# Layer norm mean of a convolution block from three pairwise sums, added on GpSimd, and two blocks

## The chip, the cores and the metric

One core of one Trainium2 chip runs one inference step of a small hybrid decoder. The metric is the device time of the kernel in microseconds (us), the median over several executions; lower is better. The profile is of one execution, and its times are counted from the start of its span.

## What is computed

The model has one convolution layer and one attention layer. The place in question is the token mixer of the convolution layer, cut from the reference:

```
def layer_norm(x, g, b):
    mu = jnp.mean(xf, axis=-1, keepdims=True)
    xc = xf - mu
    var = jnp.mean(xc * xc, axis=-1, keepdims=True)
    return xc * lax.rsqrt(var + EPS) * g + b

def conformer_conv_module(x, prev, w_glu, b_glu, w_dw, b_dw, ln_g, ln_b, w_out, b_out):
    a, g = jnp.split(x @ w_glu + b_glu, 2, axis=-1)
    u = a * jax.nn.sigmoid(g)
    u_ext = jnp.concatenate([prev, u], axis=1)
    c = depthwise_causal_conv(u_ext, w_dw) + b_dw          # 31 taps
    c = jax.nn.silu(layer_norm(c, ln_g, ln_b))
    return c @ w_out + b_out, u_ext[:, -(CONV_A_WIDTH - 1):]
```

There are 1024 prompt tokens and 32 sample tokens (8 sequences of 4), 1056 in all, and 1024 features. After this module come a gated feed-forward layer, the keys and values, the attention over a paged cache of 4096 positions, and a second feed-forward layer; the change touches none of them.

## The kernel before

Activations lie feature-major: 8 blocks (`KB`) of 128 features on the partitions, 1056 tokens along the free axis. `mT[:, k, :]` holds the convolution of block k, `xh` and `xl` the two parts of an activation that a product multiplies (a value is split into a rounded high part and the rest), `whi` and `wlo` those of a weight tile. The 1056 tokens are split in two halves of `CN` = 528 columns; a product of one half is made in two chunks of `CW2` = 264 columns.

The program is written out by hand for five engine queues (SP issues most loads, then TensorE, ScalarE, VectorE, GpSimd), each in the order of its own list, with semaphores between them. Nothing reorders it.

In the gated linear unit (`glu_pe`, `glu_act`, `glu_dve`, `glu_pool`) block m is made of a gate and a value product; ScalarE evacuates them, VectorE multiplies them into `u`, and the 31 taps are shared out: VectorE makes pairs of taps with its `SCALAR_TENSOR_TENSOR` (`tap_into`, L949), TensorE the rest from shifted copies (`taps`, L763). The three last VectorE instructions of a block (L974, L977, L978) finish `mT[:, m]` and raise `g_cv`. The last block (7) is made half by half and its convolution on TensorE alone (`last_taps_pe`, L710); ScalarE copies it out (`last_out`, L724, semaphore `g_c7`).

The layer norm is also made half by half:

- `ln_pe_mean` (L1003 to L1025) makes the mean over features, spread over all partitions, as a matmul of each convolution block with the constant matrix `mean1` (1/1024 everywhere). The eight blocks add up in PSUM; each block is two matmuls of 264 columns (the trace has two records for each). For half 0 it runs right behind the last taps of half 0, in the order 0 to 5, 7, 6. For half 1, blocks 0 to 6 run behind the squares of half 0, and block 7 some 20 us later, behind the first two output products.
- `ln_dve_centre` (L1071) subtracts the mean on VectorE; ScalarE squares (L1046) into the tiles `sq`, VectorE adds the squares in pairs (L1062), and `ln_pe_squares` (L1037) makes their mean on TensorE.
- root on ScalarE (L1056), reciprocal on VectorE (L1080), scaling on VectorE (L1092), SiLU and rounding on ScalarE (L1101, L1104), the low part on VectorE (L1088).

On TensorE the list around it is: taps of block 6 (L763), rows of the state (L649, L651), last taps of half 0 (L710), mean of half 0 (L1019), the value product of the last block for half 1 (`last_product(1, 1)`, L620), squares of half 0 (L1037), seven blocks of the mean of half 1 (L1019), rows of the state (`states(KB - 1)`, L649, L651), last taps of half 1 (L710), and the first two output products (`out_first_pair`, L1287).

On ScalarE, `states_out(KB - 1)` (L818, L819) stands ahead of the SiLU of half 0 (L1101) and waits for TensorE's `states(KB - 1)`.

GpSimd issues DMAs here: half of the shifted copies (`shifts`, L579, and `last_shifts`, L588, eight DMAs each) and the stores of the state rows (`states_stored`, L902 and L904). `last_shifts(pool, h, 1)` waits for `u` of block 7, half h (`last_u`, L992 and L994 on VectorE). The tiles `sq` lie over `xl`, which the products of the last block read.

Of the kernel before, what the change touches and what calls it, by code (L numbers as in the profile page):

```python
# [17 lines left out]
ALU = mybir.AluOpType  # L18
# [5 lines left out]
KB = D // P  # L24
# [14 lines left out]
CN = T // 2  # L39
# [4 lines left out]
CW2 = CN // 2  # L44
# [19 lines left out]
def yoco_step(nc, ins, outs):  # L64
# [16 lines left out]
    def at(name, shape, dt, offset):  # L81
        return nc.alloc_sbuf_tensor_at(name, shape, dt, offset=offset)

    def tiny(name, shape, dt=F32):
        n = 4
        for s in shape[1:]:
            n *= s
        t = at(name, shape, dt, small[0])
        small[0] += (n + 31) // 32 * 32
        return t  # L90
# [4 lines left out]
    mT = at("mT", [P, KB, T], F32, AR_AT + 16 * ROW)  # L95
# [113 lines left out]
    sq = [at(f"sq{k}", [P, T], F32, AR_AT + (8 + k) * ROW) for k in range(KB)]  # L209
# [27 lines left out]
    mean1 = tiny("mean1", [P, P])  # L237
# [21 lines left out]
    with ExitStack() as ctx:  # L259
        PS = ctx.enter_context(nc.psum_tensor("PS", [P, 8, 512], F32))  # L260

        def sem(name):
            return ctx.enter_context(nc.semaphore(name))

        ld_x = [sem(f"x_landed{t}") for t in range(TT + 1)]
# [6 lines left out]
        w_hi, w_lo, w_used = sem("weights_hi_made"), sem("weights_lo_made"), sem("weights_used")  # L272
# [8 lines left out]
        g_sig, g_ev, g_u, g_win, g_dg, g_tap, g_cin, g_cv, g_tr, g_tre, g_dve, g_out, g_of, g_ut = (sem(f"glu_{x}") for x in (  # L281
            "sigmoid", "value_copied", "u", "window_states", "diagonals", "tap_sums", "tap_sums_copied", "conv", "state_transposed",
            "state_read", "vector_step", "state_stored", "state_buffer_free", "state_gathered"))
        g_z, g_wz, g_fa, g_sd = (sem(f"glu_{x}") for x in ("neighbours_added", "paired_taps", "first_taps", "samples_summed"))
        g_sh, g_shp, g_wr = sem("glu_shifted_landed"), sem("glu_shifted_landed_pool"), sem("glu_quad_taps_read")
        g_h0, g_s7, g_s7p, g_c7 = (sem(f"glu_last_{x}") for x in ("first_half_product", "shifted_landed", "shifted_landed_pool", "conv"))
# [62 lines left out]
        def load_tile(sp, t, b, src, nb):  # L349
            if t >= RAWS:  # L350
                sp.wait_ge(w_used, t)
            sp.dma_start(raw[t % RAWS][:, 0:nb, :], src).then_inc(w_raw[t % RAWS], 16)

        def cols(w, n, k0=0, nb=KB):
            return w[k0 * P:(k0 + nb) * P, ds(n * P, P)].rearrange("(k p) n -> p k n", p=P)
# [194 lines left out]

        OUT_EARLY = 3

        def glu_sp(sp):
            def weights(t):
                if t < 2 * KB:
                    load_tile(sp, t, t % RING, cols(w_glu, (1 - t % 2) * KB + t // 2), KB)
                else:
                    load_tile(sp, t, t % RING, cols(A["conv_w_out"][0], t - 2 * KB), KB)

            for t in range(2, 5):  # L560
                weights(t)
            for m in range(KB - 1):
                shifts(sp, m, 0)
                for t in (2 * m + 5, 2 * m + 6):
                    if t <= 2 * KB:
                        weights(t)
            last_shifts(sp, 0, 0)
            weights(2 * KB + 1)
            last_shifts(sp, 1, 0)
            weights(2 * KB + 2)  # L570

        def shifts(eng, m, part):

            eng.wait_ge(g_z, m + 1)
            if m >= 1:
                eng.wait_ge(g_tap, m)
            for s in (2 * part, 2 * part + 1):
                for g in range(4):
                    eng.dma_start(shifted[32 * s:32 * s + 32, g, :], pair_sums(m)[32 * g:32 * g + 32, s:s + ZW]).then_inc((g_sh, g_shp)[part], 16)  # L579

        def last_shifts(eng, h, part):

            eng.wait_ge(g_u, KB + h)
            w = HW[h] + 4 * TAP8 - 4
            for s in (2 * part, 2 * part + 1):
                for g in range(4):
                    n = w if s < QUAD - 1 else w - 4
                    eng.dma_start(shifted7[32 * s:32 * s + 32, 2 * g:2 * g + 2, h * CN:h * CN + n],  # L588
                                  bass.AP(u[(KB - 1) % 2], 32 * g * UP + h * CN + s, [(UP, 32), (HW[h], 2), (1, n)])).then_inc((g_s7, g_s7p)[part], 16)

        def glu_pe(pe):
# [97 lines left out]
            taps(KB - 2)  # L689
            states(KB - 2)  # L690
            last_taps_pe(pe, 0)
            ln_pe_mean(pe, 0, (0, 1, 2, 3, 4, 5, 7, 6))
            last_product(1, 1)
            ln_pe_squares(pe, 0, 0, KB)
            ln_pe_mean(pe, 1, range(0, KB - 1), False)
            states(KB - 1)
            last_taps_pe(pe, 1)

# [71 lines left out]
        def pair_sums(m):  # L770
            return mT[:, KB - 1, 520:520 + 527]
# [127 lines left out]
        def glu_pool(pool):  # L899
            def states_stored(m):  # L900
                pool.wait_ge(g_tre, m + 1)
                pool.dma_start(oc_p[0, 0][:, m * P:(m + 1) * P], ustg[0:ST, 0, :]).then_inc(g_out, 16)  # L902
                for j in range(2):
                    pool.dma_start(oc_s[0].rearrange("b s d -> (b s) d")[120 * j:120 * j + 120, m * P:(m + 1) * P],  # L904
                                   ustg[:, j + 1, :]).then_inc(g_out, 16)

            def buffer_free(m):
                pool.wait_ge(g_out, 48 * (m + 1))
                pool.sem_inc(g_of, 1)

            shifts(pool, 0, 1)
            for m in range(KB - 2):
                states_stored(m)
                shifts(pool, m + 1, 1)
                buffer_free(m)
            last_shifts(pool, 0, 1)
            states_stored(KB - 2)
            buffer_free(KB - 2)
            last_shifts(pool, 1, 1)
            states_stored(KB - 1)  # L920
            buffer_free(KB - 1)

# [77 lines left out]
        def conv_block(k, half):  # L1000
            return last_conv(0) if k == KB - 1 and half == 0 else mT[:, k, half * CN:half * CN + CN]

        def ln_pe_mean(pe, half, ks, last=True):  # L1003

            bank = (0, 6)[half]
            for k in ks:
                if k == 0 and half == 0:
                    pe.wait_ge(g_sig, KB + 1)
                if k == 0 and half == 1:
                    pe.wait_ge(g_cin, KB - 1)  # L1010
                    pe.wait_ge(g_tre, KB - 1)
                if k < KB - 1:
                    pe.wait_ge(g_cv, k + 1)
                else:
                    pe.wait_ge(g_c7, half + 1)
                if k == KB - 1 and half == 1:
                    pe.wait_ge(g_sd, KB)
                for c in range(2):
                    mm = nc.tensor.matmul(PS[:, bank + c, 0:CW2], mean1[:], conv_block(k, half)[:, CW2 * c:CW2 * c + CW2],  # L1019
                                          start=k == 0, stop=last and k == ks[-1])  # L1020
            if last:
                mm.then_inc(l_m, 1)
# [1855 lines left out]
```

## Time and profile before

| what | value |
|---|---|
| time, median of 3 runs | 3057.85 us (3056.93 to 3059.32) |
| time of the profiled execution | 3060.39 us |
| its span | 3058.6 us |
| TensorE busy | 3023.2 us (99%) |
| VectorE, ScalarE, GpSimd busy | 1909.6 us (62%), 1384.1 us (45%), 420.3 us (14%) |
| chain of waits that ended last | PE 86%, DVE 8%, ACT 2%, issue 2%, DMA 1% |
| mean granted TensorE clock | 0.997 of full |

The profiled execution's own time holds 1.8 us that lie outside its span. A busy share is an average over stages, and a matmul record's duration holds the time from its issue to its end while the next one already runs, so the rate of a row of matmuls is read from the starts of the groups, not from single durations. PE, DVE, ACT and POOL stand for TensorE, VectorE, ScalarE and GpSimd.

### The profile page before, as it was taken

What the parts mean: (1) busy time and instruction counts of PE and PEld (TensorE: products, weight loads), DVE (VectorE), ACT (ScalarE), POOL (GpSimd) and SP (SyncE); (2) the same over time, 40 slices, a digit from 0 to 9 for tenths busy, and PEclk for the clock granted to TensorE, in tenths of its full rate; (3) what the DMA queues carried; (4) which work ended last, traced back from release to release, by engine and by line L of the source; (5) the groups of instructions that cost most, each with busy time, mean ns of one, the idle gap of its engine ahead of it and who ended that gap; (6) DMA issues with size and microseconds to landing.
All of it is one profiled execution on the core that took longest, in us unless ns stands there. A gap on an engine that the chain in (4) does not pass through costs nothing.

```text
span 3058.6 us, 60172 instructions
## 1 busy us (share of the span) xinstructions
PE 3023.2 (99%) x23786; PEld 2603.9 (85%) x23786; DVE 1909.6 (62%) x2761; ACT 1384.1 (45%) x2363; POOL 420.3 (14%) x604
## 2 busy tenths in 40 slices
PE   8999999999999999999999999999999999999998
PEld 7887888888999998998677777777788888999998
DVE  6998677744655345533767777777567763565522
ACT  5344643333333333323777777777543333333322
POOL 0112000000000002221433334433100000000000
PEclk9999999999999999999999999999999999999999
DMA  4232233333332335546999999999633333333332
GB/s 131 72 86 78 83 91 98 98 104 121 107 93 85 95 107 184 186 152 214 356 391 390 390 394 391 398 396 385 232 90 96 97 95 115 110 108 91 89 108 85
DMA packets 483242, 534.48 MB, mean 175 GB/s; under 512 B 22241, under 2 KB 400474, under 8 KB 482888
## 3 DMA queue, kind: packets, MB, share of 16 engines
q1 hardware_dynamic: 467254, 482.90, 46.7%
q0 software_dynamic: 15616, 47.55, 4.7%
q8 instruction: 190, 3.11, 0.4%
q14 instruction: 90, 0.74, 0.1%
q10 hardware_dynamic: 92, 0.19, 0.0%
HBM read 486.84 MB, written 33.89 MB: 170 GB/s over the span
## 4 chain that ended last, share of the span: by engine, by line
PE 86%; DVE 8%; ACT 2%; issue 2%; DMA 1%; SPq 0%; DVEq 0%; ACTq 0%
PE PS L1146 59%; PE PS L2266 8%; PE PS L2302 4%; PE PS L2279 4%; DVE mT L949 4%; PE PS L2321 2%; PE PS L2340 2%; PE PS L2331 2%; DVE wlo L377 1%; PE PS L2288 1%; PE PS L666 1%; ACT whi L372 1%; PE PS L1797 1%; PE PS L710 0%; PE PS L1019 0%
## 5 line engine op out<-in xcount | busy, mean ns | idle before, releaser
L372 ACT CAST whi<-raw 128x1024 fp32r<-128x1024 f32 (+1 forms) x368 | 379.5, 1031 | 917.5 <-PE PS L1146 872.4
L377 DVE TENSOR_TENSOR wlo<-raw,whi 128x1024 fp32r<-128x1024 f32 (+1 forms) x368 | 442.3, 1202 | 557.6 <-ACT whi L372 544.3
L1146 PE MATMUL PS<-xfh,whi 128*128 128x512 f32 (+2 forms) x2240 | 618.8, 327 | 1.0 <-DVE wlo L377 0.9
L1146 PE MATMUL PS<-xfh,wlo 128*128 128x512 f32 (+2 forms) x2240 | 615.1, 326 | 0.0
L1146 PE MATMUL PS<-xfl,whi 128*128 128x512 f32 (+2 forms) x2240 | 613.4, 325 | 0.0
L1146 PEld LDWEIGHTS PS<-xfh,whi 128*128 128x128 f32 x2240 | 379.0, 188 | 35.5 <-issue 3.4
L1146 PEld LDWEIGHTS PS<-xfl,whi 128*128 128x128 f32 x2240 | 379.6, 188 | 32.4 <-issue 0.5
L1146 PEld LDWEIGHTS PS<-xfh,wlo 128*128 128x128 f32 x2240 | 378.5, 188 | 32.9
L2266 PE MATMUL PS<-ident,kr 128*128 128x128 f32 x2048 | 276.9, 276 | 2.5 <-ACT kt L2436 2.5
L2266 PEld LDWEIGHTS PS<-ident,kr 128*128 128x128 f32 x2048 | 225.5, 140 | 50.5 <-issue 49.4
L2523 DVE COPY kt<-PS 128x512 f32<-128x512 f32 x256 | 170.8, 678 | 117.4 <-PE PS L2266 114.3
L2192 POOL TENSOR_TENSOR wq<-beta,rem 128x128 f32<-128x128 f32 (+3 forms) x192 | 195.4, 1019 | 208.1 <-PE PS L2331 164.0
L1146 PE MATMUL PS<-pZ,whi 128*128 128x512 f32 x640 | 197.5, 390 | 0.0
L1601 DVE TENSOR_SCALAR cv<-gx,fT 128x512 f32<-128x512 f32 (+1 forms) x132 | 49.4, 402 | 196.7 <-issue 190.1
L1146 PE MATMUL PS<-pA,whi 128*128 128x272 f32 x1024 | 171.5, 289 | 0.0
L2436 ACT COPY kt<-PS 128x512 f32<-128x512 f32 x256 | 152.4, 596 | 41.7 <-PE PS L2266 40.8
L1758 POOL DMA_DIRECT2D ffn_output<-m_out x24 | 13.1, 544 | 1000.2 <-ACT m_out L1715 984.9
L1146 PEld LDWEIGHTS PS<-pA,whi 128*128 128x128 f32 x1024 | 145.1, 188 | 0.6 <-issue 0.5
L1605 DVE SCALAR_TENSOR_TENSOR cv<-gx,fT,cv 128x512 f32<-128x512 f32 (+1 forms) x264 | 142.4, 581 | 3.1
L1146 PEld LDWEIGHTS PS<-pZ,whi 128*128 128x128 f32 x640 | 120.1, 188 | 25.0
L1543 ACT ACTIVATE gel<-cv 128x512 f32<-128x512 f32 (+1 forms) x88 | 56.8, 645 | 183.5 <-DVEq L1612 183.4
L949 DVE SCALAR_TENSOR_TENSOR mT<-u,vec,mT 128x513 f32<-128x513 f32 (+1 forms) x203 | 135.9, 748 | 4.3 <-ACT mT L856 4.3
(379 smaller groups left out, 5440.6 us busy)
## 6 DMA issues: line engine op xcount, KB each, us to landing
kr<-in_cache_k SPq DMA_DIRECT2D x256, 512.0 KB, 6.8
vr<-in_cache_v SPq DMA_DIRECT2D x256, 512.0 KB, 6.6
raw<-in_ffn_w_gate SPq DMA_DIRECT2D x88, 512.0 KB, 3.7
raw<-in_ffn_w_up SPq DMA_DIRECT2D x88, 512.0 KB, 3.7
raw<-in_ffn_w_down SPq DMA_DIRECT2D x64, 512.0 KB, 4.0
raw<-in_ffn_w_down SPq DMA_DIRECT2D x32, 384.0 KB, 3.5
raw<-in_conv_w_glu SPq DMA_DIRECT2D x16, 512.0 KB, 4.0
raw<-in_conv_w_out SPq DMA_DIRECT2D x16, 512.0 KB, 4.1
```

The source lines that it names most:

```text
L372: nc.scalar.copy(whi[b][:, 0:blocks_of(t), :], raw[t % RAWS][:, 0:blocks_of(t), :]).then_inc(w_hi, 1)
L377: nc.vector.tensor_tensor(wlo[t % RAWS][:, 0:n, :], raw[t % RAWS][:, 0:n, :], whi[b][:, 0:n, :].bitcast(F32), ALU.subtract).then_inc(w_lo, 1)
L949: glu_then(nc.vector.scalar_tensor_tensor(out=d, in0=src, scalar=w, in1=d, op0=ALU.mult, op1=ALU.add))
L1146: mm = nc.tensor.matmul(PS[:, s + c, 0:c1 - c0], stationary(wt, t, kw + k), x(k0 + k)[:, c0:c1], start=start and k == 0 and wt is whi and ...
L1605: then(nc.vector.scalar_tensor_tensor(out=d, in0=win(j), scalar=tap, in1=s_, op0=ALU.mult, op1=ALU.add))
L2192: nc.gpsimd.tensor_tensor(wq[hh][:, 0:w], beta[hh][:, 0:w], rem[hh][:, c0 + 1:c0 + 1 + w], ALU.mult).then_inc(a_w, 1)
L2266: mm = nc.tensor.transpose(PS[:, bank, j * P:(j + 1) * P], kr[slot][:, a * P:(a + 1) * P], ident[:])
L2279: mm = nc.tensor.matmul(PS[32 * g:32 * g + 32, 2, :], qst[:, c // SEQ_CHUNKS, a, :], kt[:, a, :], start=e == 0, stop=e == 1, skip_group_ch ...
L2302: mm = nc.tensor.matmul(PS[32 * g:32 * g + 32, 3, 0:256], wT[c % 2][:, m, 32 * g:32 * g + 32], vr[slot][:, 256 * g:256 * g + 256], start=F ...
L2321: mm = nc.tensor.matmul(PS[:, 4 + hh, 0:w], q[pr % 2][r, i * P:(i + 1) * P], k[pr % 2][r, 512 * kc:512 * kc + w], start=n == 0, stop=n == ...
L2436: nc.scalar.copy(kt[:, 0:4, m * P:(m + 1) * P], PS[:, turn_bank("page", x, 0), :].rearrange("p (a s) -> p a s", a=4)).then_inc(s_ka, 1)
L2523: nc.vector.tensor_copy(kt[:, 4:8, m * P:(m + 1) * P], PS[:, turn_bank("page", x, 1), :].rearrange("p (a s) -> p a s", a=4)).then_inc(s_kd, 1)
```

## The change

GpSimd gets a new step, `blocks_paired(half)`: three additions of 528 columns that write block 0 + block 1 into the tile `sq[1]`, block 2 + block 3 into `sq[3]` and block 4 + block 5 into `sq[5]`, for that half's columns. `ln_pe_mean` then multiplies these three sums with `mean1` where it multiplied six blocks, and blocks 6 and 7 as before. The semaphore `block_pairs` counts the sums; it is one that the loading of the input has left at 16, hence `BLOCK_PAIRS_0`. TensorE waits for a sum by that count, no longer for the single blocks 0 to 5. The first call on GpSimd waits for the products of the last block's half 0 (they read the part of `xl` under the sums' columns), the second for those of half 1.

```
         OUT_EARLY = 3
 
+        block_pairs, BLOCK_PAIRS_0 = ld_x[3], 16
+
...
             last_taps_pe(pe, 0)
-            ln_pe_mean(pe, 0, (0, 1, 2, 3, 4, 5, 7, 6))
+            ln_pe_mean(pe, 0, (0, 2, 4, 7, 6))
             last_product(1, 1)
             ln_pe_squares(pe, 0, 0, KB)
-            ln_pe_mean(pe, 1, range(0, KB - 1), False)
+            ln_pe_mean(pe, 1, (0, 2, 4, 6), False)
             states(KB - 1)
             last_taps_pe(pe, 1)
...
+            def blocks_paired(half):
+
+                if half == 0:
+                    pool.wait_ge(g_h0, 2)
+                else:
+                    pool.wait_ge(w_used, 2 * KB + 2)
+                c = slice(half * CN, half * CN + CN)
+                for k in (0, 2, 4):
+                    pool.wait_ge(g_cv, k + 2)
+                    nc.gpsimd.tensor_tensor(sq[k + 1][:, c], mT[:, k, c], mT[:, k + 1, c], ALU.add).then_inc(block_pairs, 1)
+
             shifts(pool, 0, 1)
             for m in range(KB - 2):
                 states_stored(m)
                 shifts(pool, m + 1, 1)
                 buffer_free(m)
             last_shifts(pool, 0, 1)
+            blocks_paired(0)
             states_stored(KB - 2)
             buffer_free(KB - 2)
             last_shifts(pool, 1, 1)
+            blocks_paired(1)
             states_stored(KB - 1)
             buffer_free(KB - 1)
...
-                if k < KB - 1:
+                paired = k in (0, 2, 4)
+                if paired:
+                    pe.wait_ge(block_pairs, BLOCK_PAIRS_0 + 3 * half + k // 2 + 1)
+                elif k < KB - 1:
                     pe.wait_ge(g_cv, k + 1)
                 else:
                     pe.wait_ge(g_c7, half + 1)
                 if k == KB - 1 and half == 1:
                     pe.wait_ge(g_sd, KB)
                 for c in range(2):
-                    mm = nc.tensor.matmul(PS[:, bank + c, 0:CW2], mean1[:], conv_block(k, half)[:, CW2 * c:CW2 * c + CW2],
+                    block_ = sq[k + 1][:, half * CN:half * CN + CN] if paired else conv_block(k, half)
+                    mm = nc.tensor.matmul(PS[:, bank + c, 0:CW2], mean1[:], block_[:, CW2 * c:CW2 * c + CW2],
                                           start=k == 0, stop=last and k == ks[-1])
```

GpSimd's list around the two calls, in the changed kernel, where L590, L904 and L906 are the lines that were L588, L902 and L904, and the names behind `sq` are tile numbers:

```order
L590 DMA shifted_233<-u_57 32x2x292 x4
L590 DMA shifted_233<-u_57 32x2x288 x4
L922 TENSOR_TENSOR sq_201<-mT 128x528
L922 TENSOR_TENSOR sq_203<-mT 128x528
L922 TENSOR_TENSOR sq_205<-mT 128x528
L904 DMA out<-ustg 30x128
L906 DMA out<-ustg 120x128 x2
L590 DMA shifted_233<-u_57 32x2x276 x4
L590 DMA shifted_233<-u_57 32x2x272 x4
...
```

The second call follows the last of these rows in the same form, ahead of the last store of the state rows. Each call stands behind eight DMAs that GpSimd issues.

TensorE's list at the mean of half 1, before, from the last squares to the last taps:

```order
L1037 MATMUL PS<-sq_206,mean_242 128x264 x2
L1019 MATMUL PS<-mT,mean_242 128x264 x14
L649 MATMUL PS<-ident,ut 30x128
L651 MATMUL PS<-ident,ut 120x128 x2
L710 MATMUL PS<-shifted_233,quads_232 32x248 x64
```

and the same place now:

```order
L1056 MATMUL PS<-sq_206,mean_242 128x264 x2
L1038 MATMUL PS<-sq_201,mean_242 128x264 x2
L1038 MATMUL PS<-sq_203,mean_242 128x264 x2
L1038 MATMUL PS<-sq_205,mean_242 128x264 x2
L1038 MATMUL PS<-mT,mean_242 128x264 x2
L651 MATMUL PS<-ident,ut 30x128
L653 MATMUL PS<-ident,ut 120x128 x2
L712 MATMUL PS<-shifted_233,quads_232 32x248 x64
```

Of fourteen matmuls eight are left, six of them on sums that GpSimd makes; nothing else on the list has moved. For half 0, ten of sixteen are left in the same way.

## Rows read from the trace of the kernel before

**Rows 1.** The page: span, and the chain that ended last by engine.

```profile
span 3058.6 us, 60172 instructions
...
PE 86%; DVE 8%; ACT 2%; issue 2%; DMA 1%; SPq 0%; DVEq 0%; ACTq 0%
```

**Rows 2.** Chain of waits, 245 to 300 us, in order of time: start, us, what.

```profile
257.88 7.32 PE PS L1019 x32
265.19 5.84 PE PS L620 x48
271.04 3.82 PE PS L1037 x16
274.86 6.23 PE PS L1019 x28
...
281.42 6.83 PE PS L710 x128
288.25 7.85 PE PS L1287 x33
```

**Rows 3.** Timeline of TensorE, 225 to 322 us: start, us, engine, line, tiles [idle before].

```profile
238.96 0.51 PE L620 MATMUL PS<-xh,whi 128*128 128x264 f32 x2 [2.17 <-ACT sig L851]
...
240.69 0.64 PE L620 MATMUL PS<-xh,whi 128*128 128x264 f32 x2
241.13 0.64 PE L620 MATMUL PS<-xl,whi 128*128 128x264 f32 x2
...
257.81 5.61 PE L1019 MATMUL PS<-mT,mean 128*128 128x264 f32 x24
...
264.83 0.60 PE L620 MATMUL PS<-xh,whi 128*128 128x264 f32 x2
...
274.69 6.39 PE L1019 MATMUL PS<-mT,mean 128*128 128x264 f32 x28
280.93 0.27 PE L649 MATMUL PS<-ident,ut 128*30 128x128 f32 x1
```

**Rows 4.** Timeline of VectorE, 225 to 330 us.

```profile
241.40 16.69 DVE L949 SCALAR_TENSOR_TENSOR mT<-u,vec,mT 128x513 f32<-128x513 f32 x25
...
259.52 0.75 DVE L978 SCALAR_TENSOR_TENSOR mT<-mT,vec 128x512 f32<-128x512 f32 x1
260.18 1.22 DVE L377 TENSOR_TENSOR wlo<-raw,whi 128x1024 fp32r<-128x1024 f32 x1
265.23 2.54 DVE L1071 TENSOR_TENSOR mT<-mT,PS 128x528 f32<-128x528 f32 x4 [3.83 <-PE PS L1019]
...
272.84 0.18 DVE L994 TENSOR_TENSOR u<-val,sig 128x32 f32<-128x32 f32 x1
...
279.12 1.33 DVE L1092 TENSOR_TENSOR mT<-mT,scale_ln 128x528 f32<-128x528 f32 x2
```

**Rows 5.** Timeline of GpSimd, 225 to 322 us.

```profile
241.78 4.23 POOL L588 DMA_DIRECT2D shifted<-u  x8 [1.93 <-DVE u L992]
...
273.32 4.25 POOL L588 DMA_DIRECT2D shifted<-u  x8 [20.27 <-DVE u L994]
```

**Rows 6.** Timeline of GpSimd in the attention, 1475 to 1478 us.

```profile
1475.22 1.88 POOL L2192 TENSOR_TENSOR wq<-beta,rem 128x512 f32<-128x512 f32 x1
...
1477.43 1.09 POOL L2192 TENSOR_TENSOR wq<-beta,rem 128x512 f32<-128x512 f32 x1
```

**Rows 7.** Timeline of VectorE at the same place.

```profile
1473.65 2.56 DVE L2568 TENSOR_TENSOR_SCAN rem<-rest,rem,later 128x512 f32<-128x512 f32 x2 [0.36 <-ACT rest L2464]
```

**Rows 8.** Timeline of all engines, 1493 to 1500 us.

```profile
1493.31 2.37 POOL L2177 TENSOR_TENSOR k_low<-kp,k_high 128x1024 fp32r<-128x1024 f32 x1 [3.65 <-ACT k_high L2418]
...
1493.87 2.88 DVE L2534 TENSOR_TENSOR_SCAN rems<-rests,rems,zero 128x512 f32<-128x512 f32 x1
```

**Rows 9.** Stretches of 4 us: length, busy us of each engine, PEclk, DMA, GB/s.

```profile
240.00:244.00 4.00, 4.00 (x22) 4.00 (x21) 3.92 (x7) 0.00 (x0) 2.22 (x5) 0.57 0.62 166
244.00:248.00 4.00, 4.00 (x38) 2.94 (x40) 4.00 (x7) 0.00 (x0) 2.01 (x4) 1.00 0.79 235
```

## The prediction, made before the change was run

> **What bounds the kernel now.** First the page: the chain that ended last is 86% TensorE [rows 1], so what TensorE does not have to do, or has to wait for, counts where it is on that chain. Then the chain in the stretch of the change [rows 2]: the reader is to see that one TensorE group follows on the other there, mean of half 0 (L1019, 32 records), value product (L620), squares (L1037), mean of half 1 (L1019, 28 records), last taps (L710), output products (L1287), with no other engine between them. The mean of half 0 also releases VectorE, whose centring sat idle 3.83 us until it [rows 4], and the state rows behind the mean of half 1 release ScalarE's SiLU. So whoever moves the end of these two means moves the rest of the program by as much: behind them stand products that run back to back for 7.85 us, and then a chain that starts from their end. Then the timelines of the other engines, for what the new operation will meet: VectorE runs 25 tap instructions from 241.40 for 16.69 us, 0.67 us apart, and ends block 6 with L978 at 259.52 + 0.75 = 260.27 [rows 4]; GpSimd issues eight shifted copies from 241.78 to 246.0, and eight more from 273.32 to 277.57, each time right after `u` of block 7 is made [rows 5].
>
> **What is removed.** Three blocks of each mean, so 6 blocks of 2 matmuls. Seven blocks took 280.93 - 274.69 = 6.24 us [rows 3], 0.89 us each. That is 2.7 us a half, 5.4 us in all, the most that the change can give; 0.2% of the time, about what a measurement of this kernel can tell from no change, is 6.1 us. So even the whole gain would not stand out. What matters is whether it arrives.
>
> **What is added: six additions on GpSimd.** Its own addition-like instruction on 512 columns took 1.09 us undisturbed [rows 6]; for 528 columns I take 1.09 x 528 / 512 = 1.12 us, 3.4 us for three. The trace has no GpSimd addition beside the tap instructions, but it has one beside scans, which also read two operands from SBUF. The two scans of [rows 7] took 1.28 us each, so the second ran from 1474.93 to 1476.21; GpSimd's instruction, issued at 1475.22, took 1.88 us and ended at 1477.10, 0.89 after the scan [rows 6]: it waited and then ran. The other way round, a scan issued at 1493.87 beside GpSimd's 2.37 us instruction took 2.88 us in place of 1.28 [rows 8]. It lost 1.60 us; GpSimd had 1.81 us left, so it lost all of that but 0.2. They take turns, then. One addition that has just got its turn has 0.89 x 528 / 512 = 0.92 us left, and costs VectorE 0.72 us; three cost 2.2 us. The ends are 0 (if tap instructions do not meet GpSimd's reads) and 3 x 1.12 = 3.4 us (if the whole addition is lost). I take 2.2, from the nearest rows.
>
> The Trainium skill, "SBUF — State Buffer", section "Who interferes with whom", says that a VectorE instruction with two SBUF inputs and a GpSimd instruction that reads SBUF exclude each other, and that the later one is blocked until the other's whole instruction is over. By that rule VectorE would lose the whole 3.4 us; the rows here show the exclusion, with 0.2 us less a time.
>
> **Half 0.** GpSimd is free at 246.0; even at a turn of 0.67 + 1.12 us each the three sums are there by 251.4, and TensorE wants the first at 257.81 [rows 3]. They are covered by the last taps. TensorE does the three sums by 260.5 and block 7 by 261.4. Block 6 is what is late next: VectorE, held up for 2.2 us, ends it at 262.5. With 0.1 us of handing over and 0.89 us of matmul the mean ends at 263.5, where the next product started at 264.83. So 1.3 us of 2.7 arrive (with a loss of 0 on VectorE all 2.7, with 3.4 only 0.2). VectorE's weight split behind block 6 (1.22 us) ends at 263.7, just in time for the centring. The store of the state rows behind the additions has nobody waiting for it before half 1. All later steps up to the squares hang on this mean and move 1.3 us ahead.
>
> **Half 1.** Here nothing covers the additions. They stand behind the second eight copies, which wait for `u`. These now run from 272.0 to 276.3; the sums are there at 277.4 and 278.5. The third meets VectorE's scaling, L1092, which is due at 279.12 - 1.3 = 277.8 [rows 4], waits for the second addition and runs to about 279.0; the third sum is there 0.92 us later, at 279.9. TensorE has ended the squares at 274.69 - 1.3 = 273.4 and, where it went straight on with seven blocks before, now sits idle for 4.1 us. At full clock: 277.5 to 278.4, 278.6 to 279.5, 280.0 to 280.9, and block 6 to 281.8. Before, it ended at 280.93. The 1.3 us won in half 0 and the 2.7 us of half 1 are both gone, and 0.9 us more.
>
> **The clock after the gap.** After an idle time of 2.17 us at 238.96 [rows 3] the granted clock was 0.57 over the next 4 us stretch and full again in the one after [rows 9]: a mix of the levels 2.4 and 1.2 GHz, with 4 x 0.43 / 0.5 = 3.4 us at the lower. The rows of L620 show it directly: 0.44 us from group to group (240.69 to 241.13) against (271.04 - 265.19) / 24 = 0.24 us in the later product [rows 2]. The new gap is twice as long, so I count one such spell: 3.4 us at half speed are 1.7 us of work lost, of which about 0.7 us falls into the waits for the second and third sum. That leaves 1.0 us; its ends are 0 and 1.7.
>
> **Sum.** 0.9 + 1.0 = 1.9 us later at the last taps of half 1, and from there everything moves with them. The loading of the next weight tiles, started by the end of the products, and the stages behind it keep their distances. On the profiled execution that is 3060.39 + 1.9 = 3062.3; it stood 2.5 us above the median of the runs, and the change is put on the median: 3057.85 + 1.9, about **3059.8 us**. With the whole addition lost (the 3.4 us above) half 0 wins 0.2 instead of 1.3, every step of half 1 is 1.1 us later, and it would be 3060.9.
>
> **The rivals.**
> - *The additions cost VectorE nothing, and the clock stays up.* Half 0 wins 2.7; the copies then run from 270.6 to 274.9, the sums come at 276.0, 277.1 and 278.3, and the mean of half 1 ends at 280.1: 0.8 us ahead, **3057.0 us**. For it: no row shows a tap instruction beside an addition, and clocks at full are the rule in this trace. Against: the scans, and the drop after a shorter gap.
> - *GpSimd doesn't get its turn while VectorE's taps follow closely on each other.* Then the sums of half 0 come only after 258.1, by 261.5, or by about 263.0 with the wait for one VectorE instruction at each; the mean of half 0 ends at 265.8, 2.3 us later than forecast, and so does everything behind: **3062.0 us**. Against it: [rows 6, 7], where GpSimd came in after the scan that was running; but the taps are a closer row than the scans.
> - *The low clock stays.* Slower by more than 0.2% is reached if TensorE, after the 4.1 us gap and in the halting row of sums, runs at 1.2 GHz through the mean, the state rows and the last taps. From 277.5: four blocks of 1.78 us to 284.6, state rows 0.84 us, taps 13.7 us, so 299.1 where the products began at 288.2: 10.9 us later, **3068.7 us**. It decides from about 12 us at the lower level, since each costs half a microsecond, 0.7 us is hidden, and 0.9 us come on top: 0.9 - 0.7 + 12 / 2 = 6.2. Against it: one spell of 3.4 us in [rows 9].
> - *The change does what it says: all 5.4 us arrive.* It would need the sums of half 1 at 272; GpSimd issues copies until 274.9 in the best case. I give it next to nothing.
>
> **How the numbers follow.** Forecast 0.60, additions free 0.20, no turn 0.15, clock stays low 0.04, all of it 0.01. The likeliest is 3059.8. The runs before lie 1.2 us on either side of their middle; the range goes from 3057.0 - 1.2, about 3055.8, to 3062.0 + 1.5 = 3063.5, which leaves out the last two cases and some of the scatter. Within 0.2% (3051.7 to 3064.0) lie the first three cases: 0.92 with a little off for scatter; slower 0.06; faster 0.02.
>
> **What would show it.** In the changed profile: three GpSimd additions of 1.1 to 1.8 us from 246, between the tap instructions of VectorE, whose 25 then take about 19 us; block 6 ends near 262.5, and TensorE waits for it in the mean of half 0, for a bit over a microsecond. Then the squares end about a microsecond ahead, TensorE waits some 4 us for the first GpSimd sum, the granted clock falls once, and the last taps begin at about 283.3 instead of 281.35. The forecast is wrong if the taps stay at 0.67 us apart beside the additions, if the wait in half 1 is much under 4 us, or if the last taps begin ahead of 281.3; and the sum is wrong if the shift at the output products is not found again at the end of the span.

## The result, and the profile after

The changed kernel takes 3064.84 us (median of 14 runs, 3062.12 to 3066.33), the kernel before 3058.3 us beside it. The ratio is 1.0020 with a 95% interval of 1.0013 to 1.0027, so 4.0 to 8.3 us slower: the direction of the forecast (1.9 us), at more than three times its size and outside its range. Three executions on record were far slower than all others (7703.74, 5001.8 and 4648.52 us); the ratios leave them out, and no median here moves by more than 0.2 us without them. The profiled execution took 3064.34 us, with a span of 3062.6.

First the chain of waits of the changed kernel, 245 to 305 us (start, us, what), beside [rows 2]:

```profile
244.05 15.69 DVE mT L964 x18
...
263.23 2.13 PE PS L1038 x4
265.36 6.30 PE PS L622 x48
...
273.69 3.38 POOL shifted L590 x7
...
277.96 1.32 POOL sq L922
...
279.42 5.49 PE PS L1038 x16
...
285.23 6.83 PE PS L712 x128
292.06 7.84 PE PS L1306 x33
```

Where one TensorE group followed on the other, the chain now runs over VectorE's taps (L964 is the line that was L949) up to block 6, and in half 1 over GpSimd's copies and its first addition. TensorE's timeline (232 to 300 us) shows the two gaps in brackets:

```profile
256.39 2.94 PE L1038 MATMUL PS<-sq,mean 128*128 128x264 f32 x12
259.17 1.05 PE L1038 MATMUL PS<-xl,mean 128*128 128x264 f32 x4
263.23 2.13 PE L1038 MATMUL PS<-mT,mean 128*128 128x264 f32 x4 [3.00 <-DVE mT L993]
264.78 1.01 PE L622 MATMUL PS<-xh,whi 128*128 128x264 f32 x2
...
279.42 4.59 PE L1038 MATMUL PS<-sq,mean 128*128 128x264 f32 x12 [4.02 <-POOL sq L922]
283.85 1.05 PE L1038 MATMUL PS<-mT,mean 128*128 128x264 f32 x4
284.74 0.27 PE L651 MATMUL PS<-ident,ut 128*30 128x128 f32 x1
...
285.16 6.90 PE L712 MATMUL PS<-shifted,quads 128*32 128x248 f32 x128
291.99 0.50 PE L1306 MATMUL PS<-xh,whi 128*128 128x512 f32 x1
```

The last taps and the first output product of the kernel before, from its timeline (225 to 322 us), for comparison:

```profile
281.35 6.90 PE L710 MATMUL PS<-shifted,quads 128*32 128x248 f32 x128
288.18 0.50 PE L1287 MATMUL PS<-xh,whi 128*128 128x512 f32 x1
```

All 12 matmul records of the three sums of half 0 are done by about 259; then TensorE waits 3.00 us for block 6 (L993). In half 1 it waits 4.02 us for GpSimd. Why block 6 is late stands in VectorE's timeline, first the whole row of 25 taps and what follows (225 to 330 us):

```profile
239.98 21.01 DVE L964 SCALAR_TENSOR_TENSOR mT<-u,vec,mT 128x513 f32<-128x513 f32 x25
...
262.43 0.74 DVE L993 SCALAR_TENSOR_TENSOR mT<-mT,vec 128x512 f32<-128x512 f32 x1
...
279.65 3.31 DVE L1111 TENSOR_TENSOR mT<-mT,scale_ln 128x528 f32<-128x528 f32 x2
```

The row took 16.69 us before [rows 4]; it lost 4.32. A shorter window of the same view (244.7 to 245.5 us) shows that one tap lost it all:

```profile
243.96 5.08 DVE L964 SCALAR_TENSOR_TENSOR mT<-u,vec,mT 128x513 f32<-128x513 f32 x1
```

and GpSimd's timeline (225 to 325 us) what lay beside it:

```profile
240.36 4.23 POOL L590 DMA_DIRECT2D shifted<-u  x8 [1.92 <-DVE u L1007]
244.61 3.87 POOL L922 TENSOR_TENSOR sq<-mT 128x528 f32<-128x528 f32 x3
...
273.69 4.26 POOL L590 DMA_DIRECT2D shifted<-u  x8 [22.04 <-DVE u L1009]
277.96 3.80 POOL L922 TENSOR_TENSOR sq<-mT 128x528 f32<-128x528 f32 x3
```

The three additions ran from 244.61 to 248.48 without a break, 1.29 us each, and the tap that began at 243.96 ended at 249.04, 0.56 us after the last. No turns were taken here: the tap waited for all three, although by the records it had begun 0.65 us before the first of them (why it had to wait isn't shown). The stretches of 4 us (length, busy us of each engine, PEclk, DMA, GB/s) show the clock, a spell at the lower level (1.2 GHz) around the end of each gap:

```profile
260.00:264.00 4.00, 0.99 (x3) 0.67 (x3) 3.93 (x6) 0.00 (x0) 0.00 (x0) 0.85 0.00 0
264.00:268.00 4.00, 4.00 (x24) 3.69 (x23) 2.92 (x6) 1.87 (x4) 0.00 (x0) 0.72 0.00 0
268.00:272.00 4.00, 4.00 (x33) 3.93 (x33) 4.00 (x7) 2.21 (x5) 0.00 (x0) 1.00 0.00 0
...
276.00:280.00 4.00, 0.58 (x3) 0.52 (x4) 3.80 (x2) 1.93 (x4) 3.98 (x6) 0.99 0.84 224
280.00:284.00 4.00, 4.00 (x12) 3.12 (x11) 2.96 (x2) 0.00 (x0) 1.77 (x2) 0.59 0.45 135
284.00:288.00 4.00, 4.00 (x64) 2.58 (x66) 0.79 (x2) 2.67 (x6) 1.59 (x3) 1.00 0.09 23
```

**Where the time went.** The two executions do not reach this place at the same moment (the row of taps began at 241.40 before, at 239.98 after), so I measure from the beginning of that row. Half 0 is the stretch from there to the end of the squares of half 0 (where TensorE becomes free for the mean of half 1), half 1 the stretch from there to the first of the last taps.

| | before | after | difference | forecast |
|---|---|---|---|---|
| half 0 | 274.69 - 241.40 = 33.29 | 275.40 - 239.98 = 35.42 | +2.13 | -1.3 |
| half 1 | 281.35 - 274.69 = 6.66 | 285.16 - 275.40 = 9.76 | +3.10 | +3.2 |
| together | 39.95 | 45.18 | +5.23 | +1.9 |

(275.40 is 279.42 less the wait of 4.02.) The distance to the output products stays: 291.99 - 239.98 against 288.18 - 241.40 is +5.23 again. The spans differ by 4.0, since this execution came to the row 1.42 us earlier; the medians by 6.5.

### The profile page after: what moved, and what is told of

It is laid out like the page before. It is cut to its first block, busy times and chain, and to the rows that moved or that the text cites. A ratio compares the mean times of both kernels' runs of the same rounds, so it can differ in the third digit from the quotient of the medians.

```text
span 3062.6 us, 60132 instructions
## 1 busy us (share of the span) xinstructions
PE 3021.8 (99%) x23762; PEld 2600.7 (85%) x23762; DVE 1916.6 (63%) x2761; ACT 1384.3 (45%) x2363; POOL 427.9 (14%) x610
## 4 chain that ended last, share of the span: by engine, by line
PE 85%; DVE 9%; ACT 2%; issue 2%; DMA 2%; SPq 0%; POOL 0%; DVEq 0%; ACTq 0%
PE PS L1165 59%; PE PS L2285 8%; DVE mT L964 4%; PE PS L2321 4%; PE PS L2298 4%; PE PS L2340 2%; PE PS L2350 2%; PE PS L2359 2%; DVE wlo L377 1%; ACT whi L372 1%; PE PS L2307 1%; PE PS L668 1%; PE PS L1816 1%; DMA xtok<-in_x_prompt 0%; PE PS L1203 0%
## 5 line engine op out<-in xcount | busy, mean ns | idle before, releaser
L964 DVE SCALAR_TENSOR_TENSOR mT<-u,vec,mT 128x513 f32<-128x513 f32 (+1 forms) x203 | 140.3, 773 | 4.3 <-ACT mT L858 4.3
```

The lines of the kernel that those rows point to most:

```text
L964: glu_then(nc.vector.scalar_tensor_tensor(out=d, in0=src, scalar=w, in1=d, op0=ALU.mult, op1=ALU.add))
```

## The experiments

Each edit is against the changed kernel unless it says otherwise; `...` marks what is left out. "Half 0" and "half 1" are the stretches of the table above. Times are medians; the kernel before ran on the same chip each time.

| kernel | us | before | ratio, 95% interval |
|---|---|---|---|
| the change | 3064.84 | 3058.3 | 1.0020 (1.0013 to 1.0027) |
| half0_only | 3060.56 | 3059.1 | 1.0006 (0.9997 to 1.0015) |
| half1_only | 3063.01 | 3059.1 | 1.0013 (1.0004 to 1.0022) |
| half0_spaced | 3060.54 | 3059.1 | 1.0005 (0.9997 to 1.0014) |
| clock_kept | 3062.36 | 3059.1 | 1.0012 (1.0003 to 1.0021) |
| half1_early | 3058.08 | 3059.32 | 0.9997 (0.9988 to 1.0006) |
| half1_vector | 3057.65 | 3059.32 | 0.9995 (0.9986 to 1.0004) |
| both_halves_placed | 3056.91 | 3059.32 | 0.9995 (0.9986 to 1.0004) |
| four_sums_placed | 3055.89 | 3058.65 | 0.9992 (0.9983 to 1.0001) |

half0_released_by_pe (3060.95 us), half0_one_sum (3059.13) and half0_after_store (3058.66) ran once each, so their times decide nothing; they are read for their traces.

### Half 0 alone, half 1 alone

```
half0_only:
-            ln_pe_mean(pe, 1, (0, 2, 4, 6), False)
+            ln_pe_mean(pe, 1, range(0, KB - 1), False)
-            blocks_paired(1)
-                paired = k in (0, 2, 4)
+                paired = half == 0 and k in (0, 2, 4)
half1_only:
-            ln_pe_mean(pe, 0, (0, 2, 4, 7, 6))
+            ln_pe_mean(pe, 0, (0, 1, 2, 3, 4, 5, 7, 6))
-            blocks_paired(0)
-                paired = k in (0, 2, 4)
+                paired = half == 1 and k in (0, 2, 4)
...
```

> Only half 0 uses the three sums; half 1 is made of seven blocks as before. Theory (GpSimd keeps the shared operand path through all three additions, because each next one is ready): one VectorE tap instruction lasts about 5.1 us in place of 0.75, VectorE's 25 taps about 21.0 us, TensorE waits about 3 us for block 6, and the squares of half 0 end about 2.0 us later than before, measured from the start of the taps of block 6; nothing more is lost behind, so the time is about 2 us over the kernel before (+1 to +3). Rival (half 1 makes the whole loss, half 0 only shifts slack): within 0.5 us of the kernel before.

> Only half 1 uses the three sums; half 0 is made of eight blocks as before. Theory (the two losses add up): TensorE waits about 4 us for the first sum, the clock falls once, and the last taps begin 3.2 us later than before; the time is 3 us over the kernel before (+2 to +4.5), and this and the half 0 run together make the 5 to 6.5 us of the change. Rival (the late half 0 pushes half 1 into its gap): GpSimd's copies run earlier, the wait is under 3 us and the time is within 1 us of the kernel before.

TensorE's timeline in half0_only:

```profile
264.31 1.16 PE L1037 MATMUL PS<-mT,mean 128*128 128x264 f32 x4 [3.01 <-DVE mT L992]
...
274.98 6.39 PE L1037 MATMUL PS<-mT,mean 128*128 128x264 f32 x28
```

The wait is that of the change to a hundredth, and the row of taps, begun at 241.06, took 21.02 us. But half 0 was only 274.98 - 241.06 = 33.92 us, 0.63 over before, not 2.0: block 6 took 1.16 us here and 2.13 in the change, because in this execution the granted clock stayed at 1.00 behind the gap. So the late block 6 costs 0.6 us, and a spell of low clock another 1.5 in the executions in which it comes. The median, 1.5 us over before, lies between the two; its interval holds no change too.

TensorE in half1_only:

```profile
276.73 5.56 PE L1037 MATMUL PS<-sq,mean 128*128 128x264 f32 x12 [4.17 <-POOL sq L922]
...
283.44 6.90 PE L712 MATMUL PS<-shifted,quads 128*32 128x248 f32 x128
```

Half 1 takes 283.44 - (276.73 - 4.17) = 10.88 us, 4.2 over before; its four blocks ran at 1.2 GHz nearly throughout (granted clock 0.50 from 276 to 280, 0.74 from 280 to 284). With the median of +3.9 us the theory stands that half 1 loses by itself, and the losses add up: 1.5 + 3.9 = 5.4 of 6.5 us, within the intervals.

### Half 0 with the additions spaced out

```
half0_spaced, against half0_only:
...
+                    if m == KB - 2:
+                        taps_done[a] = glu_steps[0]
...
                     pool.wait_ge(g_cv, k + 2)
+                    pool.wait_ge(g_dve, taps_done[6 + 3 * k // 2])
```

> Half 0 only, and each of the three additions waits until three more VectorE taps are done, so that no addition is ready when the one before it ends. Theory (the path is kept only as long as GpSimd has a next addition ready): three taps are lengthened by about 0.7 to 1.0 us each, the 25 taps take 18.9 to 19.8 us, block 6 is 1.2 to 2.1 us earlier than in the half 0 run, the TensorE wait is 1 to 2 us, and the time is -1 to +1 us against the kernel before. Rival (each addition costs about 1.4 us wherever it stands): the 25 taps take 21 us again and the time is 2 us over the kernel before.

Neither came. VectorE's row of taps was untouched (16.66 us), and GpSimd's first addition lasted over 12 us (VectorE's timeline in two pieces; then the view of GpSimd's line, durations min/median/max in ns):

```profile
239.91 16.66 DVE L965 SCALAR_TENSOR_TENSOR mT<-u,vec,mT 128x513 f32<-128x513 f32 x25
```

```profile
256.61 0.75 DVE L992 SCALAR_TENSOR_TENSOR mT<-PS,vec,mT 128x512 f32<-128x512 f32 x1
...
258.20 1.78 DVE L996 SCALAR_TENSOR_TENSOR mT<-mT,vec 128x512 f32<-128x512 f32 x1
```

```profile
L924 POOL TENSOR_TENSOR sq<-mT x3: 1741/1743/12249, 245.5 to 259.4; 128x528 f32<-128x528 f32 x3
```

The first addition was issued at 245.48 and ended at 257.73. It sat through 16 more taps and got in only when the row was over, where the next VectorE instruction has one operand in PSUM (L992). From there on they did take turns: the second and third addition 1.74 us each, L996 1.78 in place of 0.75. TensorE waited 3.04 us, for the sum this time; 1.5 us of that is only that it came to the mean sooner after the beginning of the row (257.88 - 3.04 - 239.91 = 14.93 against 256.39 - 239.98 = 16.41 in the change; the granted clock was 1.00 from 236 to 248 us here). Half 0 came out 273.64 - 239.91 = 33.73, 0.44 over before. The "path" of the expectations is whatever the two engines keep each other from; the traces show the exclusion, not what lies behind it. So the theory is half right at best. VectorE, too, can keep the other engine out for a whole row; but behind the row VectorE's instructions came in between two additions, although the next addition was ready.

### When does GpSimd get in? Two releases, and one addition

```
half0_released_by_pe, against half0_only:
                     pool.wait_ge(g_h0, 2)
+                    pool.wait_ge(g_tap, KB - 1)
half0_after_store, against half0_only:
-            blocks_paired(0)
             states_stored(KB - 2)
+            blocks_paired(0)
half0_one_sum, against half0_only:
-            ln_pe_mean(pe, 0, (0, 2, 4, 7, 6))
+            ln_pe_mean(pe, 0, (0, 2, 3, 4, 5, 7, 6))
-                for k in (0, 2, 4):
+                for k in (0,):
...
```

> Half 0 only, the three additions back to back as in the change, but released by TensorE's taps of block 6 (some 4 us later) and not right behind GpSimd's DMA issues. Theory (whoever has the path keeps it as long as the next instruction of its queue is ready): released in the middle of VectorE's taps, the first addition waits until VectorE's row of taps ends or is broken, as in the spaced run: it lasts about 7 us or more, the taps take 16.7 us in all, and TensorE waits for the first sum. Rival (GpSimd always gets its turn after the tap that is running): one tap of about 5 us, 25 taps in 21 us, as in the change.

> Half 0 only, the three additions behind GpSimd's store of the state rows, so again right behind DMA issues of its own, with no wait between, but about 7 us later. Theory (behind its own DMA issues GpSimd gets in between two taps): one tap of about 5 us, 25 taps in 21 us, and the sums are there by 257. Rival (the wait before the additions plays no part, whoever comes into the row of taps later waits for its end): the first addition lasts until VectorE's row of taps ends, the taps take 16.7 us, and TensorE waits for the first sum until about 258.5.

> Half 0 only, with one GpSimd addition (blocks 0+1) right behind the DMA issues in place of three. Theory (VectorE loses the whole row of additions, once): one tap lasts about 0.75 + 1.3 + 0.4 = 2.4 us, the 25 taps 18.4 us, and TensorE waits less than 0.5 us for block 6. Rival (a fixed loss at the change of hands): the 25 taps take over 20 us.

GpSimd's line in the first and in the second of them:

```profile
L923 POOL TENSOR_TENSOR sq<-mT x3: 1742/1746/8920, 249.4 to 260.0; 128x528 f32<-128x528 f32 x3
```

```profile
L922 POOL TENSOR_TENSOR sq<-mT x3: 1742/1742/6205, 250.2 to 258.1; 128x528 f32<-128x528 f32 x3
```

In both the first addition waited to the end of the row of taps, 8.9 and 6.2 us, and the taps took 16.70 and 16.69 us, as the theory of the first run had it. VectorE behind the row, in the second of them:

```profile
256.06 0.89 DVE L991 TENSOR_TENSOR mT<-mT 128x512 f32<-128x512 f32 x1
256.87 1.79 DVE L992 SCALAR_TENSOR_TENSOR mT<-mT,vec 128x512 f32<-128x512 f32 x1
258.58 2.31 DVE L377 TENSOR_TENSOR wlo<-raw,whi 128x1024 fp32r<-128x1024 f32 x1
```

Here, too, they took turns: these took 0.69, 0.75 and 1.22 us before, and the second and third addition 1.74 in place of 1.29, though all three additions stood ready one behind the other. Where the first addition ran without a wait (1.31 to 1.34 us, in the change, half0_only, half1_only and clock_kept), GpSimd kept the path for all of them; where the first had had to wait, in three runs, the rest took turns. "Whoever has the path keeps it while its next instruction is ready" thus doesn't cover all runs, and what decides isn't shown.

That the additions stand right behind GpSimd's own DMA issues is thus not what lets them in; my theory for the run half0_after_store fell. What the cases in which GpSimd got in have in common is the moment: 4.6 us after the row began (245.68 - 241.06, 244.61 - 239.98), a few hundredths ahead of the eighth tap. It was also so in clock_kept and in half0_one_sum. In the three others it was issued in the middle of a tap (5.57, 8.95 and 11.64 us after the row began). Whether the phase against the taps decides is open; it wasn't tried.

With one addition, a tap of 2.54 us (VectorE, 244.9 to 245.0 us):

```profile
244.98 2.54 DVE L963 SCALAR_TENSOR_TENSOR mT<-u,vec,mT 128x513 f32<-128x513 f32 x1
```

One costs 2.54 - 0.75 = 1.79 us, three cost 5.08 - 0.75 = 4.33: 1.27 for each more, and 0.5 once. The 25 taps took 18.50 us, as expected (18.4), and TensorE did not wait for block 6. Half 0 took 273.42 - 241.00 = 32.42 us, 0.87 under before: in this execution the one block that was saved came through whole.

### The clock kept up in the gaps

```
+                if half == 0 and k == 6:
+                    for _ in range(6):
+                        nc.tensor.matmul(PS[:, 2, 0:CW2], mean1[:], mT[:, 0, 0:CW2], start=True, stop=True)
+                if half == 1 and k == 0:
+                    pe.wait_ge(l_xc, KB)
+                    for _ in range(8):
+                        nc.tensor.matmul(PS[:, 1, 0:CW2], mean1[:], mT[:, 6, CN:CN + CW2], start=True, stop=True)
```

> The whole change, with matmuls on other data in the two gaps of TensorE (6 of 264 columns ahead of block 6 in half 0, 8 ahead of the first sum in half 1, into PSUM banks that are free; their results are used by nobody), so that it does not sit idle. Theory (part of the loss is the lower clock behind the gaps): the granted clock stays at full from 260 to 285 us, block 6 and the product behind it lose 1.3 us less, the four blocks of half 1 take about 3.9 in place of 5.3 us, and the time is about 2.5 to 3 us under the change, 3.5 to 4 over the kernel before. Rival (the waits alone make the loss): within 0.7 us of the change.

TensorE's timeline, and the stretches of 4 us:

```profile
263.98 1.69 PE L1045 MATMUL PS<-mT,mean 128*128 128x264 f32 x4 [1.87 <-DVE mT L993]
...
276.15 3.72 PE L1033 MATMUL PS<-mT,mean 128*128 128x264 f32 x16
280.24 3.67 PE L1045 MATMUL PS<-sq,mean 128*128 128x264 f32 x12 [0.36 <-POOL sq L922]
...
285.05 6.90 PE L712 MATMUL PS<-shifted,quads 128*32 128x248 f32 x128
```

```profile
264.00:268.00 4.00, 4.00 (x16) 3.67 (x17) 3.35 (x5) 1.55 (x3) 0.00 (x0) 0.57 0.00 0
...
280.00:284.00 4.00, 3.57 (x14) 2.45 (x15) 3.85 (x3) 0.00 (x0) 2.69 (x3) 1.00 0.63 183
```

In half 1 it worked: no low clock (1.00 from 280 to 284), and half 1 took 285.05 - 276.15 = 8.90 us, 0.86 less than in the change and 2.24 more than before, which is what the wait alone costs. In half 0 the six matmuls were too few in this execution, in which TensorE came to the mean 1.5 us sooner than in the change (255.61 - 240.72 = 14.89 us after the row began): 1.87 us of idle time were left, the clock fell to 0.57 all the same, and half 0 took 276.15 - 240.72 = 35.43 us, as in the change. The time, 3.3 us over the kernel before, is some 3 us under the change's distance, as expected; but the intervals of the two ratios overlap, and the trace accounts for 0.86 us of it only.

### Half 1 with the sums made early

The tiles are new, where the shifted copies of block 6 lay; half 0 is as before the change.

```
half1_early, against half1_only:
+        pair_tiles = [at(f"pair{j}", [P, CN], F32, TB_AT + 2 * ROW + 4 * CN * j) for j in range(3)]
...
+                pool.wait_ge(g_tap, KB - 1)
+                pool.wait_ge(w_lo, 2 * KB + 3)
...
-                    nc.gpsimd.tensor_tensor(sq[k + 1][:, c], mT[:, k, c], mT[:, k + 1, c], ALU.add).then_inc(block_pairs, 1)
+                    nc.gpsimd.tensor_tensor(pair_tiles[k // 2][:], mT[:, k, c], mT[:, k + 1, c], ALU.add).then_inc(block_pairs, 1)
...
+            blocks_paired(1)
             last_shifts(pool, 1, 1)
-            blocks_paired(1)
half1_vector, against half1_early:
-            blocks_paired(1)
...
             split_lo(dve, 2 * KB, 0)
+            dve.wait_ge(g_tap, KB - 1)
+            for k in (0, 2, 4):
+                nc.vector.tensor_tensor(pair_tiles[k // 2][:], mT[:, k, CN:T], mT[:, k + 1, CN:T], ALU.add).then_inc(block_pairs, 1)
```

> Half 1 only. GpSimd makes the same three sums, but into three tiles that are free by then (where the shifted copies of block 6 lay), ahead of its second eight copies, as soon as VectorE has split the weights behind block 6 and sits idle until the mean of half 0. Theory (half 1 loses only because the sums stand behind the copies): the sums are ready 8 us before TensorE wants them, it does not wait for them, the clock stays at full, VectorE loses nothing, and the last taps begin 2.7 us earlier than before, measured from the end of the squares: the time is 2.7 us under the kernel before (-3.5 to -1.5). Rival (the shared path costs VectorE wherever the additions stand): the centring behind them is late by up to 3.9 us, and the time is 0 to 2 us over the kernel before.

> Half 1 only, the three sums made by VectorE in its idle time before the mean of half 0, into the same free tiles; GpSimd adds nothing. Theory: three additions of 0.7 us fit into the 3.8 us that VectorE waits there, nothing else moves, and the time is 2.7 us under the kernel before (-3.5 to -1.5), the same as with GpSimd in that place. Rival (it is GpSimd as such, and not the place, that loses): this is at least 1.5 us faster than GpSimd's additions in the same place.

GpSimd and TensorE in half1_early:

```profile
260.56 3.90 POOL L920 TENSOR_TENSOR pair<-mT 128x528 f32<-128x528 f32 x3 [10.02 <-DVE wlo L377]
```

```profile
272.19 2.83 PE L1035 MATMUL PS<-pair,mean 128*128 128x264 f32 x12
...
277.90 6.90 PE L713 MATMUL PS<-shifted,quads 128*32 128x248 f32 x128 [1.67 <-DMA shifted<-u]
```

The sums are there long before 272.19, nothing waits for them, the clock stays up. But the gain is cut: half 1 takes 277.90 - 272.19 = 5.71 us, 0.95 under before and not 2.7, because the last taps now wait 1.67 us for the shifted copies to land, which had landed in the shadow of the longer mean. With VectorE's additions it is the same: 1.57 us of that wait, half 1 5.63. So it is the place of GpSimd's additions that loses in half 1, not GpSimd. The medians are 1.2 and 1.7 us under before, short of the 2.7 that was expected, with intervals that hold no change.

### Both halves, placed

```
both_halves_placed, against half1_early:
-            ln_pe_mean(pe, 0, (0, 1, 2, 3, 4, 5, 7, 6))
+            ln_pe_mean(pe, 0, (0, 2, 4, 5, 7, 6))
...
+                    if a in (6, 8) and m == KB - 2:
+                        dve.wait_ge(g_h0, 2)
+                        k = a - 6
+                        nc.vector.tensor_tensor(sq[k + 1][:, 0:CN], mT[:, k, 0:CN], mT[:, k + 1, 0:CN], ALU.add).then_inc(block_pairs, 1)
four_sums_placed, against both_halves_placed:
-            ln_pe_mean(pe, 1, (0, 2, 4, 6), False)
+            ln_pe_mean(pe, 1, (0, 2, 4, 5, 6), False)
-                for k in (0, 2, 4):
+                for k in (0, 2):
...
```

> Half 0: VectorE adds blocks 0+1 and 2+3 between its taps, TensorE multiplies two sums and blocks 4, 5, 7, 6. Half 1: GpSimd's three sums in VectorE's idle time, as in the run half1_early. Theory: the two additions delay block 6 by 1.3 us, which TensorE does not feel because block 6 stands last; the mean of half 0 ends 1.8 us earlier, that of half 1 another 2.7; the third addition of GpSimd may hold up VectorE's first pairing of squares by up to 0.7 us. The time is about 4 us under the kernel before (-5 to -2.5). Rival (block 6 is what half 0 waits for): half 0 gains nothing, and the time is that of the run half1_early.

> As both_halves_placed, but GpSimd makes two sums for half 1 and not three. Theory (in half 1 what ends last is now the landing of the shifted copies, so the third sum gains nothing, and its addition only holds up VectorE's first pairing of squares): that pairing takes 0.70 us again in place of 1.37, u of block 7 and with it the copies come 0.7 us earlier, and the last taps of half 1 begin 2.8 us earlier than before, counted from the start of VectorE's 25 taps of block 6; the time is 2 to 3.5 us under the kernel before. Rival (the third sum is worth its 0.9 us of TensorE): 0.2 to 0.9 us over both_halves_placed.

VectorE in both_halves_placed, then in four_sums_placed, at the first pairing of squares:

```profile
266.17 1.37 DVE L1082 TENSOR_TENSOR sq<-sq,sq 128x528 f32<-128x528 f32 x1
```

```profile
264.20 0.77 DVE L1082 TENSOR_TENSOR sq<-sq,sq 128x528 f32<-128x528 f32 x1
```

The third addition cost that pairing 0.67 us, and without it 0.07. In both_halves_placed the last taps began 279.44 - 241.66 = 37.78 us after the row of taps did, 2.17 earlier than before. That is half of the 4 us that were expected, and the median, 2.4 under, falls short too: half 0 gained 1.11 us (273.84 - 241.66 = 32.18), so the rival is refuted in this execution, but the last taps waited 1.55 us for the copies again. In four_sums_placed they began at 276.99 - 240.39 = 36.60, 3.35 earlier, of which some 0.7 us are luck: in that execution the clock did not fall in the product ahead of the taps of block 6 (1.00 from 240 to 244 us, 0.57 in the kernel before and in both_halves_placed), and VectorE's centring began 261.73 - 240.39 = 21.34 us after the row of taps did, in both_halves_placed 263.70 - 241.66 = 22.04. The time is 2.8 us under the kernel before, within the 2 to 3.5 that were expected. The interval of the ratio, 0.9983 to 1.0001, just holds no change, so the gain is likely and not shown. No run was better.

## Why the prediction was wrong

- **Bound and path: right.** What moves the two means moves all that follows; the shift at the output products equals that at the last taps (5.23 us), and what was removed is worth at most 0.2%.
- **"They take turns" and "three cost 2.2 us": wrong.** This is the step that failed, above all by its price: 0.72 us for one addition. VectorE lost 4.32 us, more than the upper end of 3.4, and a single addition with none behind it already cost it 1.79 (half0_one_sum): its whole length and 0.5 us once, where I took 0.2 off. The addition was also longer than the 1.12 us I took from 512 columns: 1.31 at the median. And in the change there were no turns: the rows of [rows 6, 7] and [rows 8] showed single instructions, each followed by something else, and I read that as taking turns, but with three additions in a row GpSimd kept the path for all of them (one tap of 5.08 us). Turns do occur, behind the row of taps in three of the experiments, and there, too, an addition cost VectorE's next instruction more than 0.72 us (in half0_after_store 1.79 - 0.75 = 1.04 and 2.31 - 1.22 = 1.09).
- **Half 0: -1.3 forecast, +2.13 measured.** Of the 3.4 us between them, 1.9 come from VectorE's loss (4.3 for 2.2), by which TensorE's wait became 3.00 us in place of a bit over one: half0_only, with the same wait and no spell of low clock, came out at +0.63. The other 1.5 come from such a spell at the end of that wait, which the forecast had counted only for half 1 and put at nothing here.
- **Half 1: right, in part by luck.** The wait of 4.02 us (forecast 4.1), the spell of low clock (0.86 us, by clock_kept; forecast 1.0), four blocks over 5.3 us, +3.10 against +3.2. But the third addition was not held up by VectorE's scaling: the scaling was (3.31 us for two, 1.33 before). The three sums still took about as long as forecast because each addition took 1.3 us in place of 1.12; the two errors cancelled.
- **The rivals.** The rival in which GpSimd gets no turn until 258 did not happen in the change; it did in three of the experiments, where it cost half 0 no more than the additions in time had: 0.44 us in half0_spaced, 273.64 - 239.91, 0.47 in half0_after_store, 272.31 - 238.55, and 1.3 in half0_released_by_pe, 275.05 - 240.46, against 33.29 before. The additions were not free, and the clock came back after each spell.
- **The rule of the Trainium skill** on the two engines ("SBUF — State Buffer", section "Who interferes with whom"), that the later instruction is blocked for the other's whole instruction, was nearer than my price: by it the loss was 3.4 us with my 1.12 us for an addition, and 3.9 with the 1.29 measured, of 4.32. As to which of the two waits, the trace does not agree: by its records the tap had begun before the first addition and waited all the same. The section does not say what happens with a row of instructions; in the change the block lasted for the row.
- **The size in the medians.** 5.2 us in the one execution, 6.5 in the medians. The low-clock spells come in some executions and not in others (half0_only had none behind the same gap of 3.0 us), so an execution can be over a microsecond off its median; that this is all of the remaining 1.3 us is not shown.

## What to carry to other kernels

Work given to an engine that shares a path with the busy one isn't off the critical path: look in which order the two queues meet, and price each instruction at its whole length and no less (here 1.8 us for one addition, 4.3 for three in a row). Before adding a wait behind an engine's DMA issues, count those issues: eight of them, 4.25 us, were worth more here than the matmuls saved. And when a stage is made shorter, see what landed in its shadow: of the 2.7 us that half 1 could give, the copies took back 1.7.

## What the runs showed of the hardware that was not expected

- VectorE's `SCALAR_TENSOR_TENSOR` with both operands in SBUF and GpSimd's `TENSOR_TENSOR` shut each other out, here for whole rows: 5.08 us for one tap behind three additions, 12.25 us for one addition behind a row of taps. The row opened for GpSimd at its end, where the next instruction reads PSUM; which of the two let it in isn't shown. Behind the row the two engines took turns by whole instructions (1.74 us an addition in place of 1.29, L996 1.78 in place of 0.75), so a row isn't always kept. VectorE's centring, with one operand in PSUM, ran at its usual 0.62 us a piece beside the additions in half1_early (four in 2.55 us, 2.54 before).
- A TensorE gap of 3.0 us came with a spell at 1.2 GHz in the change (granted clock 0.85 and 0.72 in the stretches from 260 to 268 us) and with none in half0_only (1.00 in both), at the same place of the program; one of 1.87 us came with a spell in clock_kept (0.57). The length of a gap alone did not decide it in these runs.
